# Delta-rule triangular inverse: two 64-row half blocks per head instead of one 128-row block, and a product for its transpose instead of transposes

### What is the reference?

```
def gdn_scan(q, k, v, g, beta, s0):           # chunks of 128 tokens, per head
    gcum = jnp.cumsum(g, axis=-1)
    decay = jnp.exp(jnp.where(incl, gcum[..., :, None] - gcum[..., None, :], -jnp.inf))
    a_strict = jnp.where(strict, jnp.einsum('bhcik,bhcjk->bhcij', k * beta[..., None], k) * decay, 0.0)
    sol = lax.linalg.triangular_solve(a_strict, rhs, left_side=True, lower=True, unit_diagonal=True)
    u, w = sol[..., :V], sol[..., V:]
    ...
    def step(S, inp):                          # over the chunks, in order
        v_new = ui - jnp.einsum('bhqk,bhkv->bhqv', wi, S)
        o = jnp.einsum('bhqk,bhkv->bhqv', qd, S) + jnp.einsum('bhqs,bhsv->bhqv', ai, v_new)
        S = S * dec[..., None, None] + jnp.einsum('bhsk,bhsv->bhkv', ke, v_new)
```

### What does the change do?

Levels 0 to 5 now work on the two 64x64 blocks on the diagonal of each head's matrix (rows 0 to 63 and 64 to 127), held in tiles of 4 x 64 = 256 columns; the two blocks lie in the upper and lower rows, and a matmul for each writes the same rows of PSUM (`HALVES`). Only the last level couples them: one off-diagonal 64x64 block is computed into the full TT, whose other off-diagonal block POOL has set to zero at the start. Instead of `turn`, a product TTp = Q' TB gives the transpose directly, behind the update of the same level (TB is the transpose for the half blocks). The grow of v = 0 is a product with the identity. The hardware loops over the two turns become Python loops, and the table of masks shrinks.

```diff
-        for v in range(NLEVEL):
+        for v in range(NLEVEL - 1):
...
-        level = ph.sb("level", [P, 2, NLEVEL, P])
+        level = ph.sb("level", [P, 2, LV, HALF])
...
-        T, Q = (ph.sb(n, [P, 2, GW]) for n in ("T", "Q"))
-        TT = ph.sb("TT", [P, 2, 2, GW])
+        T, Q = (ph.sb(n, [P, 2, HG * HALF]) for n in ("T", "Q"))
+        TB, TT = ph.sb("TB", [P, 2, 2, HG * HALF]), ph.sb("TT", [P, 2, 2, GW])
...
+        HALVES = (slice(0, HALF), slice(HALF, P))
+        BW = HG * HALF
+        def narrow(h):
+            return slice(h * HALF, (h + 1) * HALF)
+        def late(d):
+            return slice((1 - d) * HALF, (2 - d) * HALF)
+        def early(d):
+            return slice(d * HALF, (d + 1) * HALF)
+        def block_at(h, part):
+            return slice(h * P + part.start, h * P + part.stop)
...
-                            pool.tensor_tensor(per_head(TT[:, d, t % 2, :]), at, bc(level[:, 1 - d, 0, :], HG, 1), ALU.mult)\
-                                .then_inc(tt0_ready[d], 1)
+                            for r in HALVES:
+                                op = pool.tensor_tensor(by_block(TB[r, d, t % 2, :]), per_head(AT[r, d, t % 2, :])[:, :, r],
+                                                        bc(level[r, 1 - d, 0, :], HG, 1), ALU.mult)
+                            op.then_inc(tt0_ready[d], 1)
+                            pool.drain()
...
-                with pe.Fori(0, GDN_H // HG) as i:
+                for i in range(GDN_H // HG):
...
-                            at = slice(h * P, (h + 1) * P)
-                            if v == 0:
-                                mm = pe.transpose(Pm[d][:, at], AT[:, d, t % 2, at], ident[:])
-                            else:
-                                mm = pe.matmul(Pm[d][:, at], AT[:, d, t % 2, at], T[:, d, at], start=True, stop=True)
+                            if v == LV:
+                                mm = pe.matmul(Pm[d][late(d), narrow(h)], AT[early(d), d, t % 2, block_at(h, late(d))], T[early(d), d, narrow(h)],
+                                               start=True, stop=True)
+                                continue
+                            for r in HALVES:
+                                block = AT[r, d, t % 2, block_at(h, r)]
+                                if v == 0:
+                                    mm = pe.matmul(Pm[d][r, narrow(h)], block, ident[r, r], start=True, stop=True)
+                                else:
+                                    mm = pe.matmul(Pm[d][r, narrow(h)], block, T[r, d, narrow(h)], start=True, stop=True)
...
-                            if v < LV:
-                                mm = pe.matmul(Tp[d][:, at], TT[:, d, t % 2, at], Q[:, d, at], start=True, stop=True)
-                            else:
-                                mm = pe.matmul(TTp[d][:, at], Q[:, d, at], TT[:, d, t % 2, at], start=True, stop=True)
+                            if v == LV:
+                                mm = pe.matmul(TTp[d][early(d), narrow(h)], Q[late(d), d, narrow(h)], TT[late(d), d, t % 2, block_at(h, late(d))],
+                                               start=True, stop=True)
+                                continue
+                            for r in HALVES:
+                                mm = pe.matmul(Tp[d][r, narrow(h)], TB[r, d, t % 2, narrow(h)], Q[r, d, narrow(h)], start=True, stop=True)
                         mm.then_inc(tp_done[d] if v < LV else ttp_done[d], 1)
-                    def turn(t, d, v):
...
+                        if v < LV:
+                            for h in range(HG):
+                                for r in HALVES:
+                                    mm = pe.matmul(TTp[d][r, narrow(h)], Q[r, d, narrow(h)], TB[r, d, t % 2, narrow(h)], start=True, stop=True)
+                            mm.then_inc(ttp_done[d], 1)
...
-                                if v >= 2:
-                                    turn(t, d, v - 1)
...
-                                    dve.tensor_copy(T[:, d, :], Tp[d][:]).then_inc(t_ready[d], 1)
+                                    dve.tensor_copy(T[:, d, :], Tp[d][:, 0:BW]).then_inc(t_ready[d], 1)
```

More of the change, by code:

```diff
@@ L47 @@
 NLEVEL = 7
[L48 removed]
+HALF = P // 2
+C_END = C_LEVEL + 2 * (NLEVEL - 1) * HALF
 def constants():
@@ L69, in constants @@
             pair = (a // (2 * s) == b // (2 * s)) & ((a // s) % 2 == 1) & ((b // s) % 2 == 0)
-            at = C_LEVEL + (d * NLEVEL + v) * P
-            c[:, at:at + P] = np.where(i == j, 1.0, np.where(pair, -1.0, 0.0))
+            full = np.where(i == j, 1.0, np.where(pair, -1.0, 0.0))
+            at = C_LEVEL + (d * (NLEVEL - 1) + v) * HALF
+            for r in (slice(0, HALF), slice(HALF, P)):
+                c[r, at:at + HALF] = full[r, r]
     m = np.arange(ABIAS)[None, :] - (LAT - P)
@@ L1309, in _ @@
                 const(strict[:], C_STRICT, 2)
-                const(level[:].rearrange("p d v q -> p (d v) q"), C_LEVEL, 2 * NLEVEL)
+                sp.dma_start(level[:].rearrange("p d v q -> p (d v q)"), dr.consts[:, C_LEVEL:C_END]).then_inc(c_loaded, 16)
                 const(ones[:].unsqueeze(1), C_ONES, 1)
@@ L1333, in _ @@
                 load_gate(0)
-                with sp.Fori(0, GDN_H // HG - 1) as i:
+                for i in range(GDN_H // HG - 1):
                     for d in range(2):
@@ L1343, in _ @@
             def _(pool):
+                for d in range(2):
+                    op = pool.memset(TT[:, d], 0.0)
+                op.then_inc(tt_zeroed, 1)
                 pool.wait_ge(c_loaded, 64)
-                with pool.Fori(0, GDN_H // HG) as i:
+                for i in range(GDN_H // HG):
                     pool.wait_ge(taken_d, i * (NG // 2) + NG // 2)
@@ L1515, in _ @@
                 act.wait_ge(eps_ready, 1)
-                with act.Fori(0, GDN_H // HG) as i:
+                for i in range(GDN_H // HG):
                     act.wait_ge(q_loaded, i * 16 + 16)
@@ L1550, in _ @@
                                 act.wait_ge(ttp_done[d], i * (NCH * LV) + (t * LV + v))
-                                act.activation(TT[:, d, t % 2, :], TTp[d][:], ACT.Copy).then_inc(tt_ready[d], 1)
+                                if v < LV - 1:
+                                    op = act.activation(TB[:, d, t % 2, :], TTp[d][:, 0:BW], ACT.Copy)
+                                elif v < LV:
+                                    act.wait_ge(tt_zeroed, 1)
+                                    for r in HALVES:
+                                        op = act.activation(per_head(TT[r, d, t % 2, :])[:, :, r], by_block(TTp[d][r, 0:BW]), ACT.Copy)
+                                else:
+                                    op = act.activation(per_head(TT[early(d), d, t % 2, :])[:, :, late(d)], by_block(TTp[d][early(d), 0:BW]), ACT.Copy)
+                                op.then_inc(tt_ready[d], 1)
                     for d in range(2):
@@ L1564, in _ @@
                 dve.wait_ge(c_loaded, 64)
-                with dve.Fori(0, GDN_H // HG) as i:
+                for i in range(GDN_H // HG):
                     def w(sem, per, n):
@@ L1653, in _ @@
                                     w(ttp_done[d], NCH * LV, t * LV)
[L1654 to L1655 removed]
+                                if v < LV:
+                                    dve.tensor_tensor(by_block(Q[:, d, :]), by_block(Pm[d][:, 0:BW]), bc(level[:, d, v, :], HG, 1), ALU.mult)\
+                                        .then_inc(q_ready[d], 1)
+                                else:
+                                    dve.tensor_scalar(Q[late(d), d, :], Pm[d][late(d), 0:BW], -1.0, None, ALU.mult)\
+                                        .then_inc(q_ready[d], 1)
                             if v < LV:
```

12 lines of the change are left out of this document (4 added, 8 removed).

### What did one profiled run look like?

One profiled execution on the slowest core, in us unless ns is written; L12 is line 12 of the kernel. 1 busy time (PEld: TensorE's weight loads), 2 busy tenths in 40 slices (PEclk: granted clock), 3 DMA queues, 4 the chain that ended last, 5 costly groups with the idle time before them and its releaser, 6 DMA issues. The chain is left out here.

```text
span 3819.7 us, 46977 instructions
## 1 busy us (share of the span) xinstructions
PE 3575.4 (94%) x18468; PEld 2955.2 (77%) x18468; DVE 1838.3 (48%) x2882; ACT 1488.2 (39%) x2123; POOL 372.8 (10%) x316
## 2 busy tenths in 40 slices
PE   7978999999987987997969999999998999999998
PEld 5867888888867886996737777788776777778887
DVE  7666564475516676763164444433324444343332
ACT  6654343244323123112236555422324655542221
POOL 1430130030002212120010000000000000000000
PEclk8988999999998998998989999999999999999999
DMA  9872233233440011004332222233342222223242
GB/s 368 281 243 70 77 97 86 78 97 108 120 147 31 1 48 54 1 1 155 121 109 87 79 81 83 87 105 99 121 135 79 83 77 87 77 94 99 94 135 86
DMA packets 146119, 389.77 MB, mean 102 GB/s; under 512 B 14416, under 2 KB 34128, under 8 KB 145392
## 3 DMA queue, kind: packets, MB, share of 16 engines
q1 hardware_dynamic: 138416, 359.93, 28.9%
q0 software_dynamic: 7488, 26.88, 2.1%
HBM read 357.20 MB, written 29.56 MB: 101 GB/s over the span
## 5 line engine op out<-in xcount | busy, mean ns | idle before, releaser
L2101 PE MATMUL lay_acc<-lay_u_hi,lay_whi 128*128 128x512 f32 x2240 | 898.1, 401 | 0.0
L2101 PE MATMUL lay_acc<-lay_u_hi,lay_wlo 128*128 128x512 f32 x2240 | 874.3, 390 | 0.0
L2101 PE MATMUL lay_acc<-lay_u_lo,lay_whi 128*128 128x512 f32 x2240 | 873.0, 390 | 0.0
L2397 DVE TENSOR_TENSOR lay_wlo<-lay_stage,lay_whi 128x1024 fp32r<-128x1024 f32 x288 | 360.8, 1255 | 525.7 <-ACT lay_whi L2238 525.3
L2101 PEld LDWEIGHTS lay_acc<-lay_u_hi,lay_whi 128*128 128x128 f32 x2240 | 421.5, 188 | 106.8 <-issue 21.9
L2101 PEld LDWEIGHTS lay_acc<-lay_u_lo,lay_whi 128*128 128x128 f32 x2240 | 421.6, 188 | 91.3 <-issue 6.7
L2101 PEld LDWEIGHTS lay_acc<-lay_u_hi,lay_wlo 128*128 128x128 f32 x2240 | 420.9, 188 | 89.8
L2238 ACT ACTIVATE lay_whi<-lay_stage 128x1024 fp32r<-128x1024 f32 x288 | 302.9, 1054 | 473.3 <-PE lay_acc L2101 417.3
L854 PE MATMUL proj_lat<-proj_u_hi,proj_whi 128*128 128x512 f32 x832 | 341.7, 411 | 31.7 <-DVE proj_u_lo L1066 25.6
L1057 DVE TENSOR_TENSOR proj_wlo<-proj_stage,proj_whi 128x512 fp32r<-128x512 f32 x212 | 152.4, 720 | 372.7 <-ACT proj_whi L964 371.9
L854 PE MATMUL proj_lat<-proj_u_lo,proj_whi 128*128 128x512 f32 x832 | 328.6, 395 | 0.0
(11 more groups left out here) (418 smaller groups left out, 5760.9 us busy)
## 6 DMA issues: line engine op xcount, KB each, us to landing
lay_stage<-units_dram SPq DMA_DIRECT2D x288, 512.0 KB, 3.3
proj_stage<-in_units_dram SPq DMA_DIRECT2D x212, 256.0 KB, 2.7
front_stage<-in_w_ada_dram SPq DMA_DIRECT2D x96, 512.0 KB, 5.0
front_stage<-in_w_kv_dram SPq DMA_DIRECT2D x32, 512.0 KB, 5.0
out_stage<-in_w_out_dram SPq DMA_DIRECT2D x16, 1024.0 KB, 5.0
proj_area<-scr_arow SPq DMA_DIRECT2D x32, 256.0 KB, 4.1
tokens_x_sb<-in_xT_dram SPq DMA_DIRECT2D x4, 1536.0 KB, 9.5
proj_area<-in_xT_dram SPq DMA_DIRECT2D x16, 384.0 KB, 3.9
```

What stands on the lines that cost most here:

```text
L2101: mm = pe.matmul(bank_of(t)[:], w[:, i % SLOTS, k, :], u[:, kt, :], start=(kt == n == 0), stop=(kt == KT - 1 and n == 2))
L2397: dve.tensor_tensor(wlo[:, i % SLOTS, :, :], stage[:, i % DEEP, :, :], whi[:, i % SLOTS, :, :].bitcast(F32), ALU.subtract)\
```

### How long did it take before?

| | |
|---|---|
| median of 3 runs | 3822.91 us (3817.07 to 3824.59) |
| the profiled execution | 3821.48 us, of which 3819.7 us are its span |
| mean granted clock of TensorE in it | 0.969 |
| PE / PEld / DVE / ACT / POOL busy | 94 / 77 / 48 / 39 / 10 % |
| `gdn`, 1127 to 1734 us | 607 us: PE busy 507, DVE 400, ACT 157, POOL 115 |
| its two turns of six steps | 1183 to 1410 us and about 300 us later |

### What was predicted before the run?

PE was taken to set the pace in `gdn`; terms summed to -27.6 us a turn, -55.2 for two, with about -1 for the table and +3 for the clock: 3769 us. Overall range 3738 to 3885.

### Did it help?

Faster: a run takes 1.8% less time than it did.

The changed kernel takes 3752.06 us (median of 4 runs, 3747.80 to 3758.52) against 3820.79 for the one before, measured beside it: a ratio of 0.982, 95% interval 0.981 to 0.984. That is 69 us less, where 53 were forecast. Its profiled execution takes 3752.03 us (span 3750.2).

What follows compares the result with a forecast made beforehand.

Steps and rivals of the forecast that it cites:

- The overlap: Groups of 64x64 products on PE: upper and lower block run fully side by side, .030 us a pass, .48 a group.
- the rule of the bank: Skill page's rule: row tiles running together must not use one PSUM bank; by it, the no-overlap time of 3905 us.
- Levels without a scan part: Inverse levels with no scan part: 3.25 us against 4.69; six such levels a turn, -8.6 us.
- The wait of .25 ahead of the update: Between grow and update: of .73 us until the update may start, the other grow covers .48, so .25 shows.
- Levels behind a scan part: Levels after a scan part: 5.8 us with r against 6.35, 6.1 with o or vp and vn; DVE delays PE.
- Level 5: DVE's weighting sets this level: -.9 us five times, -.5 at t = 5, slow clock +.5 three times; together -3.5.
- Level 6 and the next v = 0: Last level and next step's first grow: 3.5 us against 6.0 at t = 0 to 2, -2.0 each; whole term -7.0.
- Steps 3 and 4: Transition to the next step, set by POOL: 8.5 us against 8.07, +.45 twice; possible slow clock afterwards, +3 in all.
- the range of its own case: Forecast's own range, 3740 to 3797 us, from pass price (-14 to +14) and switches around scan parts (-16 or +8).
- the first rival: The halves do not run side by side on PE: slower, 3905 us, deciding from .042 us a pass; chance 18%.
- Handshakes: Fixed waits between engines eat the gain: some 60 levels each .5 us longer, 3800 us; chance 14%.
- Clock at 1.2 GHz: PE's clock stays low through the steps, as waits recur and half the array idles: about 3970 us; chance 4%.

Runs made afterwards that it cites:

- late_product: The changed kernel with the product for the transpose moved behind the level's scan part, same matmuls: 3724.20 us, ratio 0.975.
- half_turn: The changed kernel with half blocks, but transposes of T by an identity product behind the next level's grow: 3728.42 us, ratio 0.976.
- serial_halves: The changed kernel with each group's four upper halves issued first, then the four lower, so neighbours share rows: 3791.63 us, ratio 0.992.
- same_rows: The changed kernel with both halves' operands in levels 0 to 5 taken from rows 0 to 63, results still on their own rows: 3824.43 us, ratio 1.001.

### Why was the prediction right, point by point?

- **The overlap** (.030 a pass paired): measured .467 us for 16, .029. The choice against the rule of the bank rested on one pair of rows and held.
- **Levels without a scan part**: 3.25 forecast, 3.08 measured; the two terms of .06 for a load don't show in it. The wait of .25 ahead of the update is .23 (two groups of 1199.05 end .93 later, the update begins at 1200.21).
- **Levels behind a scan part**: 5.8 and 6.1 forecast, 5.76, 6.02 and 6.08 measured. That DVE is the engine waited for there was right, and late_product and half_turn show it: with other work in that wait a level takes 5.2.
- **Level 5**, from grow to update at t = 0: 5.64 before, 4.75 forecast, 4.13 measured (1202.12 to 1206.25). The weighting itself became shorter, 3.65 for 4.20 us, which the forecast had left at its length.
- **Level 6 and the next v = 0** was the largest miss. From the update of level 5 to level 1's grow at t = 0, 9.27 us before (1212.72 to 1221.99) became 6.06 (1206.25 to 1212.31); the forecast's terms make it 7.84. Update and product of level 5 took 2.92 (to 1209.17) and not 3.84, since the clock came back before their end. Level 6 and v = 0 took 3.14 and not 4.0 (of which .5 for the slow clock): I had added groups one after the other, but level 6's passes start between those of the product ahead of them, on other rows or columns, as in serial_halves.
- **Steps 3 and 4**: 8.5 forecast for the transition, 8.99 measured. The second AT ends 8.03 us after scan part 5 begins, .5 later than before and not .2. The slow clock was the larger error: half of 1.7 us was counted at each of four places, but 1.2 GHz is granted for 6.8 us at each, and level 1 of t = 4 takes 5.07 us up to its scan part (1303.19 to 1308.26) where that of t = 3 takes 3.22.

Step by step, from level 1's first grow to the next step's, first turn, worked out from the timelines (t = 5 up to its last update); the forecast column is the sum's terms:

| step | before | after | difference | forecast |
|---|---|---|---|---|
| t = 0 | 34.9 | 23.7 | -11.2 | -7.2 |
| t = 1 | 36.0 | 26.0 | -10.0 | -6.7 |
| t = 2 | 38.5 | 28.2 | -10.3 | -5.8 |
| t = 3 | 38.7 | 36.7 | -2.0 | -2.0 |
| t = 4 | 38.8 | 38.5 | -0.3 | -2.0 |
| t = 5 | 35.7 | 32.5 | -3.2 | -3.9 |
| sum | | | -37.0 | -27.6 |

Two turns of -37 are 74 of the 78; the rest lies between the turns. Steps 0 to 2 were undervalued by 24 us in two turns, steps 3 to 5 overvalued by 5, and 8 us of the time outside the stage came back in this execution. So 3769 was 17 too high, inside the range of its own case: the mechanism held, and the terms that were off were sizes. That it was no more than 17 is in part luck: the stage was missed by 25. The range itself was added up loosely: 544 passes in 12 steps, two thirds of them, at .004 make 17 and not 14, and the terms as given (-30, +22) end at 3791 and not 3797. Nor does the .042 a pass, from which on the first rival was to decide, follow from the terms given, by which the two lines meet between .050 and .057. Measured were .029 a pass and 3752 us, so none of this decided.

**The rivals.** No overlap: 3905 was its price; where overlap is really taken away, the kernel takes 4005, with a lower clock as well (a mean of .67 over the first turn's steps). Handshakes: levels came out within .2 us of the forecast, none longer. Clock at 1.2 GHz: in the steps it fell behind the waits for POOL and for the weighting alone, but in same_rows, where only half of the rows were fed, a slow clock went with the loss of the whole gain.

What stays open: how the some 4 us of the written-out loops and the scatter of other phases divide the last few us, and what overlap alone, without the clock, is worth by measurement.

### What carries over to other kernels?

Before two small products are given to two parts of the array, price the pass alone and paired: here the pass alone costs .058 us, the pair the same, and the change stands or falls with it. Once PE is quick, look for work in its order that stands ahead of something another engine waits for: moving the product behind the scan part, POOL's preparation ahead of its tables and the weighting into DVE's pauses gave another 68 us, as much as the change itself. And a wait of a few us costs more than its length when the clock falls behind it: behind 2.40 us of waiting for POOL, level 1 took 5.07 us for 3.22.

### What did the hardware show unasked?

- Two 64x64 passes with the same rows and different columns of the array run together too, .467 us for 16; with both the same, .933.
- Passes further down PE's queue start ahead of earlier ones on rows or columns that are free: .575 a group in serial_halves, and level 6 in the changed kernel.
- PE without idle time had 1.2 GHz for 20 us and more while only rows 0 to 63 were fed.
- POOL slows DVE's weighting (3.65 and 3.66 for 2.18 us) and not its state update from PSUM (2.14, 2.15).
